# Second chunk's row tiles loaded in the weights' queue, ahead of the key weights

### Which function is being tuned?

```python
def hybrid_layer(...):
    mod = (c_act @ w_ada + b_ada)[:, None, :]
    sh1, sc1, g1, sh2, sc2, g2 = jnp.split(mod, N_MOD, axis=-1)
    h = rmsnorm(x, norm1_g) * (1 + sc1) + sh1
    q, k, v, fg, xin, bg, cg = jnp.split(h @ w_in, IN_SPLITS, axis=-1)
    q, k = rmsnorm(q per head, q_norm_g), rmsnorm(k per head, k_norm_g)
    logf = log_sigmoid(fg + b_forget)
    attn = forgetting_attention(q, k, v, logf)      # causal, 8 heads of 64
    conv = bg * causal_dwconv(cg * xin, conv_mix_w)
    x = x + g1 * (concat([attn, conv]) @ w_out)
    h2 = rmsnorm(x, norm2_g) * (1 + sc2) + sh2
    u_gate, u_val = jnp.split(causal_dwconv(h2 @ w_up, ffn_conv_w), 2, axis=-1)
    return x + g2 * ((silu(u_gate) * u_val) @ w_down)
```

### What was edited?

Tiles 4 to 7 of x are issued by GpSimd, in its queue between the modulation panels and WK. Tiles 4 and 5 go to two places of their own (`XE`: in the memory of `QC[2]`, `QC[3]` and of `PT`); tiles 6 and 7 go to `X[0]` and `X[1]`, after tiles 0 and 1 have been scaled and squared. SyncE loads only tiles 8 to 15 in the old manner. The transposes and evictions of tiles 4 to 7 are placed behind the four key groups of chunk 0, one by one, instead of behind key, query and convolution groups. The model's assumed landing times are changed. The first `ex` waits until tile 5 has been read, and the first `qc` into QC[2] until tile 4 has been read.

```diff
@@ -19,7 +19,7 @@
 
 SEMS = [
 
-    "d_pk", "d_kb", "d_x0", "d_x1", "d_x2", "d_x3", "d_ada0", "d_ada1", "d_ada2", "d_ada3", "d_ada4", "d_ada5", "d_ada6", "d_ada7",
+    "d_pk", "d_kb", "d_x0", "d_x1", "d_x2", "d_x3", "d_x4", "d_x5", "d_x6", "d_x7", "d_ada0", "d_ada1", "d_ada2", "d_ada3", "d_ada4", "d_ada5", "d_ada6", "d_ada7",
     "d_adaL0", "d_adaL1", "d_wv", "d_wk", "d_wc0", "d_wc1", "d_wc2", "d_wc3", "d_wq", "d_kf0", "d_kf1", "d_kf2", "d_kf3",
     "d_stg", "d_x50", "d_x51", "d_x52", "d_x53", "d_o50", "d_o51", "d_o52", "d_o53", "d_wdn", "d_up0", "d_up1", "d_up2",
     "d_yx0", "d_yx1", "d_t0", "d_t1", "d_t2", "d_t3", "d_t4", "d_t5", "d_t6", "d_t7", "d_out0", "d_out1",
@@ -115,7 +115,7 @@
             out += us + extra.get(n, [])
         return out
 
-    proj += lane(keyed_units(0), {0: [("na", 4)], 1: [("nb", 4), ("na", 5)], 4: [("nb", 5), ("na", 6)]})
+    proj += lane(keyed_units(0), {0: [("na", 4), ("nb", 4), ("na", 5)], 1: [("nb", 5), ("na", 6)], 2: [("nb", 6), ("na", 7)], 3: [("nb", 7)]})
     for tc in range(3):
         extra = {}
 
@@ -123,8 +123,7 @@
             extra.setdefault(n, []).extend(us)
 
         if tc == 0:
-            at(2, ("nb", 6), ("na", 7))
-            at(6, ("nb", 7))
+            pass
         else:
             at(7, ("ev", 4 * tc + 7))
         if tc < 2:
@@ -256,13 +255,13 @@
     def floor(self, u):
         k = u[0]
         if k == "ns" and 4 <= u[1] < 8:
-            return (57.3, 64.3, 72.2, 79.6)[u[1] - 4]
+            return (54.0, 55.0, 56.0, 57.0)[u[1] - 4]
         if k == "h":
             v = u[1]
             if v[0] == "qk" and v[1] == 0:
-                return 52.3 if v[2] >= 4 else 58.6
+                return 59.0 if v[2] >= 4 else 65.5
             if v[0] == "cx" and v[1] == 0:
-                return (64.8, 70.4, 76.3, 83.0)[v[2]]
+                return (70.5, 75.4, 80.3, 85.0)[v[2]]
         if k == "mod" and u[1] < 2:
             return (86.0, 90.4)[u[1]]
         return 0.0
@@ -893,6 +892,7 @@
         CONV = [view(O_MIX + 16384 + tc * 4096, [128, 4, 512], BF16) for tc in range(4)]
         WADA = [view(O_MIX + i * 4096, [128, 8, 256], BF16) for i in range(8)]
         WADAL = [WADA[3], WADA[7]]
+        XE = [view(O_MORE, [128, 1024], F32), view(O_PT, [128, 1024], F32)]
         PT = [view(O_PT + i * 2048, [128, 1024], BF16) for i in range(3)]
         X = [view(O_X + i * 4096, [128, 1024], F32) for i in range(2)]
         XN = [view(O_XN + i * 2048, [128, 1024], BF16) for i in range(2)]
@@ -960,6 +960,8 @@
 
         def tile_of(t):
 
+            if t in (4, 5):
+                return XE[t - 4]
             return X5[t % 4] if t in (2, 3) or t >= 16 else X[t % 2]
 
         def tensor_program(pe):
@@ -1151,10 +1153,7 @@
                 if u[0] == "ns":
                     t = u[1]
                     if t < 16:
-                        if t in (2, 3):
-                            act.wait_ge(s["d_x%d" % t], 16)
-                        else:
-                            act.wait_ge(s["d_x%d" % (t % 2)], 16 * (t // 2 + (0 if t >= 4 else 1)))
+                        act.wait_ge(s["d_x%d" % (t % 2 if t >= 8 else t)], 16 * (t // 2 - 2 if t >= 8 else 1))
                     elif t < 24:
                         act.wait_ge(s["v_res"], 2 * (t - 16) + 2)
                     else:
@@ -1226,6 +1225,10 @@
                     i = u[1]
                     tc, h, kind, blocks, width = ITEMS[i]
                     act.wait_ge(s["pe_s"], i + 1)
+                    if i == 0:
+
+                        act.wait_ge(s["v_xn"], 6)
+                        act.wait_ge(s["a_ssq"], 6)
                     if i >= 3:
                         act.wait_ge(s["pe_a"], i - 2)
                         act.wait_ge(s["a_p"], i - 2)
@@ -1380,6 +1383,10 @@
                 elif u[0] == "qc":
                     k = N[u] + 8
                     dve.wait_ge(s["pe_qk"], k)
+                    if k == 10:
+
+                        dve.wait_ge(s["v_xn"], 5)
+                        dve.wait_ge(s["a_ssq"], 5)
                     if k > 12:
                         sem, val = fin_read(k - 4)
                         dve.wait_ge(s[sem], val)
@@ -1532,6 +1539,11 @@
                 if i == 2:
                     pool.dma_start(out=WV, in_=Dm["w_v"]).then_inc(s["d_wv"], 16)
                 pool.dma_start(out=WADA[i], in_=Dm["w_ada"][PANELS[i]]).then_inc(s["d_ada%d" % i], 16)
+            for t in range(4, 8):
+                if t >= 6:
+                    pool.wait_ge(s["v_xn"], t - 5)
+                    pool.wait_ge(s["a_ssq"], t - 5)
+                pool.dma_start(out=tile_of(t), in_=Dm["x"][t * 128:(t + 1) * 128, :]).then_inc(s["d_x%d" % t], 16)
             pool.dma_start(out=WK, in_=Dm["w_k"]).then_inc(s["d_wk"], 16)
             pool.dma_start(out=WQ, in_=Dm["w_q"]).then_inc(s["d_wq"], 16)
             for j in range(4):
@@ -1643,13 +1655,10 @@
             for t in range(4):
                 sp.dma_start(out=tile_of(t), in_=Dm["x"][rows(t), :]).then_inc(s["d_x2" if t == 2 else "d_x3" if t == 3 else "d_x%d" % t], 16)
             for u in SEQ:
-                if u[0] == "xn" and 2 <= u[1] and u[1] + 2 < NT:
+                if u[0] == "xn" and 6 <= u[1] < 14:
                     t = u[1]
                     sp.wait_ge(s["v_xn"], t + 1)
                     sp.wait_ge(s["a_ssq"], t + 1)
-                    if t == 2:
-
-                        sp.wait_ge(s["d_ada7"], 16)
                     sp.dma_start(out=X[t % 2], in_=Dm["x"][rows(t + 2), :]).then_inc(s["d_x%d" % (t % 2)], 16)
                 elif u[0] == "tr":
                     t = u[1]
```

### Where does the old version spend its time?

One profiled execution on the slowest core, in us unless ns is written; L12 is line 12 of the kernel. 1 busy time (PEld: TensorE's weight loads), 2 busy tenths in 40 slices (PEclk: granted clock), 3 DMA queues, 4 the chain that ended last, 5 costly groups with the idle time before them and its releaser, 6 DMA issues.

```text
span 948.7 us, 14585 instructions; the slowest of 8 cores (938.4 to 948.7 us)
## 1 busy us (share of the span) xinstructions
PE 854.9 (90%) x4362; PEld 401.1 (42%) x4448; DVE 545.7 (58%) x737; ACT 463.3 (49%) x674; POOL 185.0 (20%) x218
## 2 busy tenths in 40 slices
PE   0476886799799979999999999999999999999998
PEld 0332442355354424444444444444444444444443
DVE  4655655464454434335357788874357888877322
ACT  2236656657877768678633444444113444443000
POOL 3000015020402371200003333230001333331000
PEclk9978999999999989999999999999999999999999
DMA  9997057946200221197759877661775444450332
GB/s 181 179 196 156 23 80 143 104 86 118 51 1 23 78 68 45 47 239 204 180 165 212 155 123 122 114 109 45 225 174 147 76 70 87 69 88 1 108 115 89
DMA packets 54650, 106.62 MB, mean 112 GB/s; under 512 B 28592, under 2 KB 29872, under 8 KB 54192
## 3 DMA queue, kind: packets, MB, share of 16 engines
q0 software_dynamic: 13968, 47.73, 31.2%
q1 hardware_dynamic: 40608, 57.96, 21.9%
HBM read 129.29 MB, written 16.78 MB: 154 GB/s over the span
## 4 chain that ended last, share of the span: by engine, by line
PE 78%; DMA 7%; DVE 5%; issue 5%; ACT 3%; POOL 1%; DVEq 0%; ACTq 0%; SPq 0%; another core or an unknown queue 0%; POOLq 0%
PE ps L1124 31%; PE ps L1003 18%; PE ps L1141 16%; PE ps L1090 5%; PE ps L1107 5%; DMA arena<-x 4%; DMA arena<-w_ada 3%; PE ps L1046 1%; ACT arena L1232 1%; DVE arena L1398 1%; DVE arena L1386 1%; PE ps L1066 1%; PE ps L1094 1%; DVE arena L1280 1%; ACT arena L1207 1%
## 5 line engine op out<-in xcount | busy, mean ns | idle before, releaser
L1124 PE MATMUL ps<-arena 128*128 128x512 bf16 x1379 | 303.7, 379 | 1.7 <-issue 0.2
L1003 PE MATMUL ps<-arena 128*128 128x512 bf16 x991 | 251.8, 390 | 13.2 <-DVE arena L1386 5.9
L1124 PEld LDWEIGHTS ps<-arena 128*128 128x128 bf16 x1408 | 137.7, 98 | 166.1 <-issue 0.6
L1232 ACT ACTIVATE arena<-ps 128x1024 bf16<-128x1024 f32 (+2 forms) x160 | 139.9, 893 | 60.4 <-PE ps L1094 39.0
L1003 PEld LDWEIGHTS ps<-arena 128*128 128x128 bf16 x1016 | 98.6, 100 | 131.5 <-issue 29.2
L1141 PE MATMUL ps<-arena 128*128 128x512 bf16 x690 | 151.5, 379 | 0.7
L1488 DVE SCALAR_TENSOR_TENSOR arena<-ps,arena 128x1023 f32<-128x1023 f32 x88 | 112.7, 1280 | 50.9 <-ACT arena L1261 27.9
L1261 ACT ACTIVATE arena<-ps,arena 128x1024 f32<-128x1024 f32 x88 | 97.7, 1110 | 87.7 <-PE ps L1124 87.5
L1491 DVE SCALAR_TENSOR_TENSOR arena<-ps,arena 128x1022 f32<-128x1022 f32 x88 | 112.8, 1282 | 9.5 <-DVE arena L1488 0.5
L1141 PEld LDWEIGHTS ps<-arena 128*128 128x128 bf16 x704 | 68.8, 98 | 83.1
L1090 PE MATMUL ps<-arena 128*128 128x512 bf16 (+3 forms) x315 | 88.2, 350 | 10.0 <-DVE arena L1403 8.5
(11 more groups left out here) (93 smaller groups left out, 673.0 us busy)
## 6 DMA issues: line engine op xcount, KB each, us to landing
arena<-w_up POOLq DMA_DIRECT2D x44, 512.0 KB, 5.2
arena<-x SPq DMA_DIRECT2D x32, 512.0 KB, 5.6
arena<-w_ada POOLq DMA_DIRECT2D x24, 512.0 KB, 10.4
arena<-x1d SPq DMA_DIRECT2D x24, 512.0 KB, 5.2
x1d<-arena SPq DMA_DIRECT2D x16, 512.0 KB, 4.0
out<-arena SPq DMA_DIRECT2D x16, 512.0 KB, 2.9
arena<-w_down POOLq DMA_DIRECT2D x22, 256.0 KB, 6.8
arena<-w_out SPq DMA_DIRECT2D x8, 512.0 KB, 3.5
```

Of the source, the lines that this page charges most:

```text
L1003: ins = pe.matmul(bank(BANK[u]), lhs, rhs, start=kc == 0, stop=kc == 7)
L1124: ins = pe.matmul(P[:, t2 * 512:(t2 + 1) * 512], UPAN[idx % 3][:, kc, gv * 128:(gv + 1) * 128], H2T[:, kc, hf * 1024 + t2 * 512:hf * 1024 ...
L1232: act.activation(out=PT[i % 3][:, 0:width], in_=bank(BANK["s", i], 2)[:, 0:width], func=AF.Exp).then_inc(s["a_p"], 1)
```

### How fast was the old version?

| what | before |
|---|---|
| median of 3 runs | 948.66 us (947.83 to 951.38) |
| profiled execution, its own time | 950.45 us |
| its span, slowest core | 948.7 us (cores 938.4 to 948.7) |
| busy share of PE, DVE, ACT, POOL | 90%, 58%, 49%, 20% |
| chain that ended last, by engine | PE 78%, DMA 7%, DVE 5%, issue 5%, ACT 3% |
| of it, arena<-x and arena<-w_ada | 4% and 3% |
| arena<-x | 32 loads of 512 KB |

### Faster or slower?

New time over old: 0.9884, so faster.

| what | before | after |
|---|---|---|
| median | 950.02 us (4 runs, 947.83 to 952.13) | 938.66 us (4 runs, 936.17 to 941.37) |
| ratio to before, 95% interval | | 0.9884 [0.9855, 0.9913] |
| profiled execution, its own time and span | 950.45 us, 948.7 us | 939.05 us, 937.5 us |
| first scores of attention | 89.38 us | 86.55 us |
| first matmul of the FFN | 472.5 us | 461.2 us |

The change makes the kernel 1.2% faster, 11.4 us by the medians. On the slowest core the lead at the FFN's first matmul is already 11.3 us, so all of it is made ahead of that: the spans differ by 11.2 us.

What follows compares the result with a forecast made beforehand. TensorE bounds the whole span, but full DMA engines and waits leave it idle 10.7 us from 60 to 90 us. About 7 us recovered after a new 4 us wait, nothing for the clock, gave 941.5 us, range 935 to 948.

Steps and rivals of the forecast that it cites:

- That the two waits of 4.68 us are waits for row tiles and disappear when these land early: First chunk, ahead of two transposes: TensorE stands twice for 4.68 us until VectorE has scaled the tile; early tiles remove this.
- ScalarE's stand for tile 6 until 83.16 us: First chunk: tile 6, issued at 65.09, lands after 17.93 us; ScalarE stands, query norms behind it; early loading removes this.
- About 4 us of new idle time ahead of the keys: Before the first key group: later key weights cost TensorE an estimated 4 us of new idle time.
- The last convolution weights land as before: Weight loads: the last convolution weights keep their landing time, while the key weights land later.
- First scores 10 us sooner: Start of attention: scores, at 89.38 us before, begin some 10 us sooner once the waits and ScalarE's stand disappear.
- About 7 us of idle time recovered from 60 to 90 us, after the new wait, and nothing for the clock: 60 to 90 us: of TensorE's 10.7 us idle, about 7 recovered net of the new wait; no clock gain counted.
- The gain reaches the end: Behind the first scores: TensorE bounds the work and its later waits hang on its own progress, so the gain should last.
- the 10.8 us that I had taken as the bound: Key weights: delayed by up to 10.8 us, the time of 2.1 MB at 195 GB/s; in the bad case, about 953 us.
- that half of these tiles stood in their way before: Key weight loads: half of the four tiles already stood in the way, hence only 4 us of new idle time.

### Why was the prediction right on the time and wrong on several of its steps?

The forecast was 941.5 us (935 to 948), a gain of about 7 us; measured were 938.66 us, ratio 0.9884 [0.9855, 0.9913], a gain of 11.4 us.

**The main cause.** In the first chunk TensorE stood twice for 4.68 us ahead of the transposes of tiles 4 and 5, because ScalarE's norms of these tiles stood in its list behind the keys' squares and norms, and the transposes stood directly behind those key and query groups on TensorE. The change puts these norms ahead of the keys' work, and loads the tiles early enough for that. Four runs show that this order and the early loads are needed together. With the new loads and the whole old order the ratio was 1.0024 [0.9990, 1.0059], and the two waits measured 4.69 and 4.68 us. With only the norms and scalings of tiles 4 and 5 moved, on the old loads, it was 1.0014 [0.9996, 1.0033], with ScalarE standing 4.17 and 6.26 us for loads. With those four instructions moved and the new loads it was 0.9900 [0.9866, 0.9933], nearly the whole gain of the change. The whole new order on the old loads gave 1.0048 [1.0000, 1.0097], with one wait of 14.52 us for tile 6.

- *That the two waits of 4.68 us are waits for row tiles and disappear when these land early: the step that failed.* They disappear with the order; the landing only allows it. The trace of the kernel before had it already: here is ScalarE's timeline there, with the norms of tiles 4 and 5 (L1165), each behind a norm of the keys (L1209):

```profile
61.67 0.63 ACT L1209 ACTIVATE arena<-arena 128x512 f32<-128x512 f32 x1
62.21 1.04 ACT L1165 ACTIVATE arena<-arena 128x1024 bf16<-128x1024 f32 x1
...
74.91 0.63 ACT L1209 ACTIVATE arena<-arena 128x512 f32<-128x512 f32 x1
75.44 1.04 ACT L1165 ACTIVATE arena<-arena 128x1024 bf16<-128x1024 f32 x1
```

  Neither norm has a bracket of idle time: ScalarE came to it from other work, so the tile was there. (On six of the other cores ScalarE stood 0.23 to 1.28 us for tile 4, on none for tile 5.) The wait that TensorE shows names VectorE, VectorE's names ScalarE, and there the chain has to be followed into ScalarE's list and not to the load. The Trainium skill, in "PSUM — Partial Sum Buffer", section "Engine vs sequencer instructions", says that the queues of ScalarE, VectorE and GpSimd are strictly first in, first out; the runs here agree, since moving the four instructions in their lists removed waits of 4.69 and 4.68 us with the same loads.
- *ScalarE's stand for tile 6 until 83.16 us.* It was a true wait for a load (5.90 us), and the early tiles remove it. But its removal did not pay for the keys' delay: with the new loads and the old order ScalarE stood for no load of x, and the kernel was no faster (1.0024). With tiles 6 and 7 issued only ahead of the last convolution weights, most of the stand was gone too (0 to 1.80 us left), part of the keys' delay as well, and the ratio was 0.9972 [0.9948, 0.9997].
- *About 4 us of new idle time ahead of the keys.* Right: 3.22 us on the slowest core of the change's profile, 3.22 to 6.12 us on the eight. The key weights landed at about 58.7 us after 52.0 us (issue plus time to landing: 21.70 + 37.0 us, and 6.43 + 45.6 us). Where two of the tiles stood behind the keys instead, with the old order, the ratio was 0.9972 instead of 1.0024, so in that order the delay has a price of about half a per cent, which the gain has to carry.
- *The last convolution weights land as before.* They landed later, at 87.1 us after 83.0 us on the mean over the eight cores (issue of the last of them plus the longest time to landing); TensorE shows no wait for them on the slowest core.
- *First scores 10 us sooner: another step that failed.* They came 2.8 us sooner (86.55 after 89.38 us; 3.4 us on the mean over the cores). In the change the transposes of tiles 6 and 7 stand ahead of the scores, each with 2.63 us of wait for VectorE. The rest of the gain came behind the scores: from there to the FFN's first matmul the kernel now takes 374.6 us, where it took 383.1 us. Nearly the same total is reached another way when only the four instructions move and tiles 6 and 7 stay among the convolutions: scores at 80.72 us and then 379.7 us.
- *About 7 us of idle time recovered from 60 to 90 us, after the new wait, and nothing for the clock: the term that was mis-sized.* TensorE's busy time rose by 4.4 us in that stretch and fell by 3.2 us from 50 to 60 us, where the new wait lies, so the net is 1.3 us (rounded); another 4.5 us came from 90 to 110 us, where it idles no more. Busy time times granted clock, a rough estimate of mine from the rows of these three stretches, changes by 6.7 (60 to 90), 5.9 (90 to 110) and -2.5 us (50 to 60), 10.2 us in all, near the 11.2 us by which the spans differ. Of it 5.8 us are busy time, and the other 4.4 us go with the clock: 0.91 instead of 0.77 from 60 to 90 us, and 1.00 instead of 0.91 from 90 to 110 us. On the mean over the eight cores the same product gives 10.0 us, 7.1 us of it busy time.
- *The gain reaches the end.* Right: 11.3 us of lead at the FFN's first matmul, 11.2 us at the end.

That the time came into the range is in part luck. The forecast took the new order for something that follows from the landing, and the change happened to contain it; and of the 7 us that it sought from 60 to 90 us only 1.3 us came there on the slowest core, while the stretch from 90 to 110 us, which it did not count, and the clock, which it put at nothing, gave the rest.

What stays open: which part of the new order shortens the stretch behind the first scores by 8.4 us. It points to the order and not to the loads that the whole new order on the old loads took 372.4 us there. With the second pair's transposes put back among the convolutions the ratio was 0.9943 [0.9917, 0.9968] and that stretch took 385.1 us, but there the placement of scores and convolutions changed as well. Not run: the four instructions moved, with tiles 6 and 7 issued behind the keys, so it is not known whether the second pair has to come early too.

### What carries over to other kernels?

When TensorE waits behind VectorE and VectorE behind ScalarE, look, on every core, whether ScalarE itself was idle ahead of the instruction. Where it was not, the wait is one for the order of its list, and here an earlier load did not shorten it (4.69 us after 4.68 us). A load and the place of its first use are one change: here each alone gave 1.0024 and 1.0014, and together 0.9900. A wait of TensorE can also cost clock in the work behind it (eight matmuls took 3.62 us behind a wait of 4.68 us, and 1.89 us once it was gone), so its removal is to be priced with the group that follows.

### What did the runs show of the hardware that was not expected?

The clock does not follow the length of one wait. In the change's profile TensorE waited 2.63 us ahead of the third transpose and the eight matmuls behind it took 1.89 us, at a granted clock of 1.00 (70.6 to 72.2 us; that is the level of 2.4 GHz); it waited 2.63 us again ahead of the fourth, and the next eight took 3.35 us, at 0.53 (76.0 to 79.1 us; mostly the level of 1.2 GHz). Ahead of the first of these waits TensorE had worked from 62.54 to 67.5 us, ahead of the second from 70.12 to 72.7 us. Behind the first wait of 4.68 us, in the kernel before, the eight took 3.62 us at 0.50 (66.0 to 69.4 us). Also, loading 2.1 MB ahead of the keys delayed them by 6.7 us (58.7 after 52.0 us; 5.7 us on the mean over the cores), less than the 10.8 us that I had taken as the bound. The forecast's reason, that half of these tiles stood in their way before, holds in part at most: in the kernel before, tiles 4 and 5 were issued at 45.42 us, and on the six cores where ScalarE stood for tile 4 its norm began only at 58.8 us or later, after the keys had landed.
